# A two-layer hybrid decoder trunk on 8 cores: gate products in two rounded parts, an 18-slot ring, rows by way of DRAM

## The chip, the cores and the metric

The kernel runs on 8 cores of one Trainium2 chip. Each core makes 128 of the 1024 output positions and works alone; nothing is exchanged. The metric is the device time of the slowest core in microseconds (us). TensorE does the products, VectorE and ScalarE the elementwise work, SyncE issues nearly all loads to 16 DMA engines.

## What is computed

Layer 0 is an RG-LRU (eight heads of 128 channels) beside a short gated convolution, layer 1 a pooling mixer. Both stand between an adaLN with shift, scale and gate from the conditioning `c`. Cut to what matters here:

```python
mod = silu(c) @ mod_w[layer] + mod_b[layer]
shift, scale, gate = split(mod, 3)
h = rmsnorm(x, norm_g[layer]) * (1 + scale) + shift
# layer 0
xa, ga, gb_post, gc_pre, v, gb = split(h @ w_in)
xc = causal_dwconv(xa, conv_w, conv_b)              # 4 taps
r = sigmoid(xc_head @ w_a + b_a)                    # 128x128 for each head
i = sigmoid(xc_head @ w_x + b_x)
a = exp(-8 * r * softplus(-lam)); u = sqrt(1 - a*a) * i * xc
ya = linear_scan(a, u)
yb = gb_post * causal_dwconv(gc_pre * v, sc_conv_w)
x = x + gate * (concat(ya * silu(ga), yb * silu(gb)) @ w_out)
# layer 1: pooled differences, a product for each group, gate, w_out; then the final rmsnorm
```

## The kernel before

**Tiles.** Channels lie on the 128 partitions, positions along the free dimension. The scan needs the whole past, so each core computes `xa` and the recurrence for all 1024 positions, and everything else for its own 128 and a halo (143 or 145 columns). All of it is in float32.

**The ring.** Weights of one unit (128 x 1024 floats, 512 KB) go through `ring`, with `RING` = 21 slots. `weight_units` lists the units in order; SyncE issues the load of unit n once unit n - 21 is released, and strictly in that order: while it waits for one slot, no later load is issued. A unit of weights for TensorE is released by its product (`unit_full`), a unit of modulation weights by VectorE's product with accumulation over `c` (`mod_used`). Beside the ring stand `xr` (weights of `xa` of heads 3 to 7), `raw_g` (the two gate matrices of a head) and `w_first` (`xa` of heads 0 to 2).

**The start.** TensorE makes `xa` of heads 0 to 2 from the not yet normalised input (`first_heads`), and VectorE then scales each (`keep_xa`). What the shift adds to them is a constant per channel: 24 products of `w_first` with the shift (`first_shares`, L962), from which ScalarE makes `xa_const` and adds it. `head_step` makes `xa` of heads 3 to 7, eight steps a head; ten steps come ahead of the head loop, the other 30 among the products of heads 0 to 5.

**The head loop.** For head j TensorE runs `gc`, step, `v`, step, `ga`, step, `gbp`, gate product r, step, gate product i, `gb`, step. In heads 6 and 7 there are no steps. The gate products (`gate_product`, L996) take the convolved input `XC[j % 2]` (128 x 1024) once `tap_done` has counted three taps of that head. The banks of the token products alternate, so `v(j)` waits for VectorE to have read `gb(j-1)`. VectorE's turn of the loop is: `gate_b(j-1)`, `gated_input(j-1)`, the copy of `gc`, two taps, `short_input`, the third tap, `restart` and `rooted` of j - 1, the short convolution, the gate with `ga`, the recurrence of j - 1 (`recur`: a product, the scan, a product), the product with `gbp`, and then four late modulation units (heads 0 to 5; none in 6 and 7). ScalarE's turn ends with the sigmoid of `gb`, the first part of the next head's convolution (`convolve`, L461), an exponential and a square root.

**After the heads.** 16 output units (`out0`, L1088), the second layer's input (`pv`, 16 units with 8 late modulation units among them, L1129), its gates (`pg`, L1138), the group products (`grp`, L1152) and the output (`out1`, L1169 to L1171). This last product already is in two rounded parts: ScalarE rounds each unit to `w_hi` (L547), VectorE subtracts (L882), and the same is done to `Y1`; three products stand for one. The gate of layer 1 is turned into a row by two products with ones (`spread(1)`, L1031).

## Time and profile before

| | us |
|---|---|
| median of 3 runs | 383.18 |
| lowest, highest | 383.14, 383.57 |
| profiled execution, own time | 384.32 |
| its span, slowest core | 382.5 |
| spans of the 8 cores | 380.1 to 382.5 |
| TensorE busy | 369.6 (97% of the span) |
| VectorE busy | 250.5 (65%) |
| ScalarE busy | 167.5 (44%) |
| mean DMA rate | 250 GB/s |

The busy shares are means over stages with different limits. The profile gives an f32 product as two records, so 64 records of L996 are 32 products. The chain that ended last names what the end of the kernel waited for at each point; a piece of it is given with its start, its length and, after x, its records. A timeline shows one engine's instructions in order, and in brackets how long the engine was idle ahead of one and what released it.

### The profile page before, as it was taken

How to read it: one execution, taken by the hardware profiler on the slowest of the kernel's cores; microseconds unless marked ns; L12 is line 12 of the kernel's file. 1: busy time of each engine (PE TensorE's matmuls, PEld its weight loads, DVE VectorE, ACT ScalarE, POOL GpSimd, SP SyncE). 2: the span in 40 equal slices, each digit the busy share in tenths (PEclk: the TensorE clock that was granted, in tenths of full speed). 3: DMA queues.
4: the chain of work that ended last, by engine and by line, in shares of the span. 5: the costliest groups of instructions: out<-in, count | busy, mean ns of one | idle time of the engine just before them, and what ended most of it. 6: DMA issues, size and time to landing. Idle time of an engine off the chain costs nothing.

```text
span 382.5 us, 5419 instructions; the slowest of 8 cores (380.1 to 382.5 us)
## 1 busy us (share of the span) xinstructions
PE 369.6 (97%) x2132; PEld 284.7 (74%) x2132; DVE 250.5 (65%) x453; ACT 167.5 (44%) x193; POOL 1.1 (0%) x13
## 2 busy tenths in 40 slices
PE   8999899999999999999999899999999999999992
PEld 8644445557575766767676778999999999999772
DVE  1677899005679597887879599641258852097863
ACT  4446318420573809266372868801151101062751
POOL 1000000000000000000000000000000000000000
PEclk9999999999999999999999999999999999999998
DMA  7999999996197997949994967399949999999201
GB/s 191 307 332 328 334 298 335 335 332 215 42 272 249 217 315 170 314 130 296 332 308 163 275 216 223 109 250 320 267 111 313 331 326 347 326 314 315 84 0 55
DMA packets 27528, 95.62 MB, mean 250 GB/s; under 512 B 3056, under 2 KB 4208, under 8 KB 27504
## 3 DMA queue, kind: packets, MB, share of 16 engines
q1 hardware_dynamic: 27504, 95.29, 80.0%
q8 instruction: 17, 0.28, 0.3%
q14 instruction: 7, 0.06, 0.1%
HBM read 94.75 MB, written 0.52 MB: 249 GB/s over the span
## 4 chain that ended last, share of the span: by engine, by line
PE 81%; DVE 6%; DMA 5%; SPq 5%; ACT 1%; issue 1%; ACTq 0%
PE psum L1016 21%; PE psum L984 18%; PE psum L1088 8%; PE psum L1129 8%; PE psum L1138 7%; PE psum L996 7%; DMA h<-in_x 5%; PE psum L1152 4%; SPq L357 3%; DVE ring L615 2%; PE psum L1171 2%; PE psum L1170 2%; PE psum L1169 2%; DVE h L644 2%; PE psum L962 1%; SPq L359 1%
## 5 line engine op out<-in xcount | busy, mean ns | idle before, releaser
L1016 PEld LDWEIGHTS psum<-h,ring 128*128 128x128 f32 x640 | 82.7, 190 | 17.2 <-issue 15.3
L1016 PE MATMUL psum<-h,ring 128*128 128x143 f32 (+1 forms) x640 | 83.8, 286 | 1.1 <-ACT bufs L471 1.1
L984 PE MATMUL psum<-h,xr 128*128 128x512 f32 x160 | 74.3, 593 | 0.1
L615 DVE SCALAR_TENSOR_TENSOR ring<-ring,c_row 128x1024 f32<-128x1024 f32 x48 | 56.5, 1219 | 4.5 <-DMA ring<-in_mod_first 4.2
L984 PEld LDWEIGHTS psum<-h,xr 128*128 128x128 f32 x160 | 28.5, 190 | 25.6 <-issue 25.6
L943 PE MATMUL psum<-h,w_first 128*128 128x512 f32 x96 | 41.8, 593 | 0.0
L943 PEld LDWEIGHTS psum<-h,w_first 128*128 128x128 f32 x96 | 18.1, 190 | 22.1 <-issue 21.3
L1088 PE MATMUL psum<-y,ring 128*128 128x143 f32 x256 | 32.3, 284 | 0.0
L1088 PEld LDWEIGHTS psum<-y,ring 128*128 128x128 f32 x256 | 31.8, 189 | 0.0
L675 DVE SCALAR_TENSOR_TENSOR bufs<-bufs,params 128x1024 f32<-128x1024 f32 x24 | 30.7, 1281 | 0.6
L1129 PE MATMUL psum<-H,ring 128*128 128x143 f32 (+3 forms) x256 | 30.1, 279 | 0.7 <-ACT H L527 0.7
L1129 PEld LDWEIGHTS psum<-H,ring 128*128 128x128 f32 x256 | 29.9, 190 | 0.9 <-issue 0.9
L996 PE MATMUL psum<-bufs,raw_g 128*128 128x512 f32 x64 | 29.7, 592 | 0.0
L1138 PE MATMUL psum<-H,ring 128*128 128x128 f32 x256 | 28.7, 275 | 0.0
L1138 PEld LDWEIGHTS psum<-H,ring 128*128 128x128 f32 x256 | 28.7, 192 | 0.0
L882 DVE TENSOR_TENSOR ring_lo<-ring,w_hi 128x1024 fp32r<-128x1024 f32 x16 | 19.4, 1223 | 11.8 <-ACT w_hi L547 11.6
L547 ACT ACTIVATE w_hi<-ring 128x1024 fp32r<-128x1024 f32 x16 | 16.9, 1058 | 16.5 <-DMA ring<-in_out 12.2
L492 ACT ACTIVATE bufs<-psum,params 128x1024 f32<-128x1024 f32 x8 | 8.9, 1114 | 30.0 <-PE psum L996 30.0
L996 PEld LDWEIGHTS psum<-bufs,raw_g 128*128 128x128 f32 x64 | 11.6, 190 | 11.5 <-issue 11.5
L717 DVE COPY GC<-psum 128x145 f32<-128x145 f32 x8 | 2.5, 308 | 21.4 <-PE psum L1016 21.4
L826 DVE SCALAR_TENSOR_TENSOR X<-psum,gate,x_tail 128x143 f32<-128x143 f32 x8 | 2.9, 367 | 19.1 <-PE psum L1088 19.1
L1152 PE MATMUL psum<-DIF,ring 128*128 128x128 f32 x128 | 14.5, 275 | 0.0
(137 smaller groups left out, 420.5 us busy)
## 6 DMA issues: line engine op xcount, KB each, us to landing
ring<-in_tok SPq DMA_DIRECT2D x40, 512.0 KB, 15.1
ring<-in_mod_late SPq DMA_DIRECT2D x32, 512.0 KB, 9.2
ring<-in_out SPq DMA_DIRECT2D x32, 512.0 KB, 12.8
ring<-in_mod_first SPq DMA_DIRECT2D x16, 512.0 KB, 18.8
ring<-in_pv SPq DMA_DIRECT2D x16, 512.0 KB, 6.7
ring<-in_pg SPq DMA_DIRECT2D x16, 512.0 KB, 11.3
h<-in_x SPq DMA_DIRECT2D x8, 512.0 KB, 17.7
ring<-in_grp SPq DMA_DIRECT2D x8, 512.0 KB, 15.9
```

Source lines behind the costliest of these rows:

```text
L547: nc.scalar.activation(w_hi[:, n % HI_SLOTS, :], slot(("out1", n)), ACT.Copy).then_inc(w_hi_ready, 1)
L615: nc.vector.scalar_tensor_tensor(out=slot(unit), in0=slot(unit), scalar=1.0, in1=c_row[:, :], op0=ALU.mult, op1=ALU.mult, accum_out=mods[: ...
L675: nc.vector.scalar_tensor_tensor(out=XC[i % 2], in0=XA[i % XA_SLOTS][:, LEAD - back:LEAD - back + S], scalar=par("conv_w", (LEAD - back) * ...
L882: nc.vector.tensor_tensor(rest_of(("out1", n)), slot(("out1", n)), w_hi[:, n % HI_SLOTS, :].bitcast(F32), ALU.subtract)\
L943: ins_ = nc.tensor.matmul(psum[:, 2 * head + half, :], w_first[:, k, head * P:(head + 1) * P], h[:, k, cols], start=k == 0, stop=k == KB - 1)
L984: ins_ = nc.tensor.matmul(psum[:, REST_BANK[i > 0] + half, :], xr[:, i % XR_SLOTS, k * P:(k + 1) * P], h[:, k, cols], start=k == 0, stop=k ...
L996: ins_ = nc.tensor.matmul(psum[:, 2 + 2 * which + half, :], raw_g[:, i % G_SLOTS, at], XC[i % 2][:, cols], start=True, stop=True)
L1016: ins_ = nc.tensor.matmul(psum[:, bank, 0:n], slot(unit)[:, k * P:(k + 1) * P], h[:, k, S - n:], start=k == 0, stop=k == KB - 1)
L1088: ins_ = nc.tensor.matmul(psum[:, OUT_BANK[m], 0:TN], slot(("out0", n))[:, k * P:(k + 1) * P], y0[:, (1 - part) * HEADS + k, :], start=(pa ...
L1129: ins_ = nc.tensor.matmul(psum[:, n % 8, 0:TN - before], slot(unit)[:, k * P:(k + 1) * P], H1[:, k, before:], start=k == 0, stop=k == KB - 1)
L1138: ins_ = nc.tensor.matmul(psum[:, n, m * P:(m + 1) * P], slot(unit)[:, k * P:(k + 1) * P], H1[:, k, HALO:], start=(m, k) == (0, 0), stop=k ...
L1152: ins_ = nc.tensor.matmul(psum[:, GROUPS + n, m * P:(m + 1) * P], slot(unit)[:, at:at + P], DIF[:, GB * GORDER[n] + k, :], start=(m, k) == ...
```

## The change

1. **Gate products in two rounded parts.** ScalarE rounds the convolved input to `xc_hi`, VectorE subtracts it to `xc_lo` (`conv_rest`); the same for the two gate matrices, `g_hi` (`round_gates`) and `g_lo` (`gate_rest`), for head j + 1 during head j. Each half of a gate product is three rounded products instead of one f32 product, and waits for `g_lo_ready` and `xc_lo_ready`.
2. **The constants of heads 0 to 2** come from three new units of the ring, `xa_cols` (the columns of `w_in` turned), which VectorE multiplies by the shift with accumulation. For that the shift must lie along the free dimension on all partitions: ScalarE issues a DMA of it, 1024 single floats, to DRAM (`turned`) and a second one back into `gate_row`, broadcast. `first_shares` goes.
3. **The gate row of layer 1** takes the same way, issued by SyncE among the `grp` units. `spread(1)` goes.
4. **The ring** has 18 slots instead of 21; the 24 late units of the first three parts are spread as 3 for each of the eight heads. Those of heads 6 and 7 are read after the last recurrence.
5. The sums of squares and the first row are read one column block later; the banks of heads 6 and 7 start with 6, 7 instead of 0, 1.

```diff
-RING = 21
+RING = 18
-LATE_AT = {j: range(4 * min(j, 6), 4 * min(j + 1, 6)) for j in range(HEADS)}
+LATE_AT = {j: range(3 * j, 3 * (j + 1)) for j in range(HEADS)}
...
-    TBANK = {op: 6 + n % 2 if op[1] < HEADS - 2 else (6, 7, 0, 1)[n % 4] for n, op in enumerate(TOKEN_OPS)}
+    TBANK = {op: 6 + n % 2 if op[1] < HEADS - 2 else (6, 7, 0, 1)[(n + 2) % 4] for n, op in enumerate(TOKEN_OPS)}
...
+        turned = [nc.dram_tensor(f"turned{n}", [D], F32, kind="Internal").ap() for n in range(2)]
...
+        def column_of(n):
+            return turned[n].rearrange("(k p) -> p k", p=P)
+
+        def row_of(n):
+            return turned[n].rearrange("(a n) -> a n", a=1).broadcast_to([P, D])
...
+                if unit == ("grp", 0):
+                    sp.wait_ge(gate1_ready, 1)
+                    sp.dma_start(column_of(1), gate[:, 1, :], allow_slow_non_contiguous=True).then_inc(gate1_out, 16)
+                if unit == ("grp", 4):
+                    sp.wait_ge(gate1_out, 16)
+                    sp.wait_ge(ya_ready, HEADS)
+                    sp.dma_start(gate_row[:, :], row_of(1)).then_inc(gate_row_in, 16)
...
+            act.wait_ge(shift_ready, 1)
+            act.dma_start(column_of(0), shift[:, 0, :],
+                          allow_slow_non_contiguous=True).then_inc(shift_out, 16)
             for k in range(KB):
                 act.wait_ge(normed, k + 1)
-                act.wait_ge(shift_ready, 1)
+                if k == GB + 1:
+                    act.wait_ge(shift_out, 16)
+                    act.dma_start(gate_row[:, :], row_of(0)).then_inc(shift_row_in, 16)
...
+            def round_gates(i):
+
+                act.wait_ge(*gates_landed(i))
+                if i >= 2:
+                    act.wait_ge(i_full, i - 1)
+                nc.scalar.activation(g_hi[:, i % 2, :], raw_g[:, i % G_SLOTS, :], ACT.Copy).then_inc(g_hi_ready, 1)
...
+                act.wait_ge(tap_done, LEAD * (j + 1))
+                if j:
+                    act.wait_ge(i_full, j)
+                nc.scalar.activation(xc_hi[:, :], XC[j % 2], ACT.Copy).then_inc(xc_hi_ready, 1)
                 act.wait_ge(unit_full, FULL[tok("ga", j)])
...
                 if j + 1 < HEADS:
                     convolve(j + 1)
+                    round_gates(j + 1)
...
+            def gate_rest(i):
+
+                dve.wait_ge(g_hi_ready, i + 1)
+                if i >= 2:
+                    dve.wait_ge(i_full, i - 1)
+                nc.vector.tensor_tensor(g_lo[:, i % 2, :], raw_g[:, i % G_SLOTS, :], g_hi[:, i % 2, :].bitcast(F32),
+                                        ALU.subtract).then_inc(g_lo_ready, 1)
...
+            dve.wait_ge(shift_row_in, 16)
+            for i in range(AHEADS):
+                dve.wait_ge(*landed(("xa_cols", i)))
+                nc.vector.scalar_tensor_tensor(out=slot(("xa_cols", i)), in0=slot(("xa_cols", i)), scalar=1.0,
+                                               in1=gate_row[:, :], op0=ALU.mult, op1=ALU.mult,
+                                               accum_out=xa_const[:, i:i + 1]).then_inc(mod_used, 1)
...
                 short_conv(j)
+                conv_rest(j)
...
-                for n in LATE_AT[j]:
-                    late_modulation(n)
+                if j + 1 < HEADS:
+                    gate_rest(j + 1)
+                if j < HEADS - 2:
+                    for n in LATE_AT[j]:
+                        late_modulation(n)
...
             recur(HEADS - 1)
+            for j in range(HEADS - 2, HEADS):
+                for n in LATE_AT[j]:
+                    late_modulation(n)
...
-                pe.wait_ge(*gates_landed(i))
-                pe.wait_ge(tap_done, (CONV - 1) * (i + 1))
+                pe.wait_ge(g_lo_ready, i + 1)
+                pe.wait_ge(xc_lo_ready, i + 1)
                 for half in range(2):
                     cols = slice(half * HALF, (half + 1) * HALF)
-                    ins_ = nc.tensor.matmul(psum[:, 2 + 2 * which + half, :], raw_g[:, i % G_SLOTS, at],
-                                            XC[i % 2][:, cols], start=True, stop=True)
+                    bank = psum[:, 2 + 2 * which + half, :]
+                    nc.tensor.matmul(bank, g_hi[:, i % 2, at], xc_hi[:, cols], start=True, stop=False)
+                    nc.tensor.matmul(bank, g_lo[:, i % 2, at], xc_hi[:, cols], start=False, stop=False)
+                    ins_ = nc.tensor.matmul(bank, g_hi[:, i % 2, at], xc_lo[:, cols], start=False, stop=True)
```

On VectorE, between head 0 and head 1, this stood in a row before: the gate with `ga` (`SGA`), the product with `gbp`, four late modulation products, the gate with `gb` (`SGB`).

```order
L809 TENSOR_TENSOR SGA<-psum,SIGA 128x143
L814 TENSOR_TENSOR SC<-psum,SC 128x143
L615 SCALAR_TENSOR_TENSOR ring,mods<-ring,c_row 128x1024 x4
L737 TENSOR_TENSOR SGB<-psum,SIGB 128x143
L741 TENSOR_TENSOR y<-SC,SGB 128x143
```

The same place now:

```order
L741 TENSOR_TENSOR xc_lo<-bufs,xc_hi 128x1024
L686 TENSOR_TENSOR bufs<-bufs,masks 128x8x3
L873 TENSOR_TENSOR SGA<-psum,SIGA 128x143
L878 TENSOR_TENSOR SC<-psum,SC 128x143
L733 TENSOR_TENSOR g_lo<-raw_g,g_hi 128x256
L650 SCALAR_TENSOR_TENSOR ring,mods<-ring,c_row 128x1024 x3
L791 TENSOR_TENSOR SGB<-psum,SIGB 128x143
L795 TENSOR_TENSOR y<-SC,SGB 128x143
```

The rest of the next head's gates stands ahead of the late products (three instead of four) and of the gate with `gb`; the rest of the convolved input stands ahead of the gate with `ga`.

On ScalarE, the turn of head 0 now ends and that of head 1 begins like this; `g_hi` is the rounding of the next gates, `xc_hi` that of the convolved input.

```order
L543 ACTIVATE SIGB<-psum 128x143
L484 ACTIVATE bufs<-bufs,params 128x1024
L493 ACTIVATE g_hi<-raw_g 128x256
L552 ACT_TABLE_LOAD
L552 ACTIVATE A<-bufs,c 128x1024
L554 ACT_TABLE_LOAD
L554 ACTIVATE M<-M,cst 128x1024
L501 ACTIVATE bufs<-psum 128x1024
L516 ACTIVATE xc_hi<-bufs 128x1024
```

Before, the same stretch held neither rounding:

```order
L507 ACTIVATE SIGB<-psum 128x143
L461 ACTIVATE bufs<-bufs,params 128x1024
L515 ACT_TABLE_LOAD
L515 ACTIVATE A<-bufs,c 128x1024
L517 ACT_TABLE_LOAD
L517 ACTIVATE M<-M,cst 128x1024
L471 ACTIVATE bufs<-psum 128x1024
```

The rounding of the next gates stands behind the sigmoid of `gb` and the next head's convolution.

On VectorE at the end of the head loop, from the last `rooted` (`rstd_row`) on, now:

```order
L754 TENSOR_TENSOR rstd_row<-rstd_row,M 128x1024
L760 SCALAR_TENSOR_TENSOR rstd_row<-A,rstd_row 128x1024
L763 SCALAR_TENSOR_TENSOR M<-A,rstd_row 128x1024
L766 TENSOR_TENSOR y<-M,SGA 128x143
L650 SCALAR_TENSOR_TENSOR ring,mods<-ring,c_row 128x1024 x6
L701 TENSOR_TENSOR shift<-mods,params 128x8
L896 SCALAR_TENSOR_TENSOR X<-psum,gate,x_tail 128x143 x8
```

Before, `X` followed the last recurrence (`y<-M,SGA`) at once; six late products (L650) now stand between.

## Rows read from the trace of the kernel before

**Rows 1.** The page, chain that ended last: share of each engine.

```profile
PE 81%; DVE 6%; DMA 5%; SPq 5%; ACT 1%; issue 1%; ACTq 0%
```

**Rows 2.** The chain in order of time: start us, us, what.

```profile
43.21 3.42 DVE ring L615 x6
...
69.58 1.78 PE psum L962 x16
...
83.39 1.97 PE psum L1016 x16
...
101.53 1.95 PE psum L1016 x16
...
118.47 1.72 PE psum L996 x4
...
210.84 1.95 PE psum L1016 x16
...
242.32 21.55 PE psum L1088 x176
...
351.71 0.23 PE psum L1169
351.94 0.23 PE psum L1170
352.18 0.24 PE psum L1171
...
362.91 1.72 PE psum L1031 x4
...
375.87 0.70 DVE M L908
```

**Rows 3.** Timeline of VectorE in head 7: start us, us, then the instruction.

```profile
229.53 0.29 DVE L737 TENSOR_TENSOR SGB<-psum,SIGB 128x143 f32<-128x143 f32 x1
...
237.90 0.77 DVE L730 SCALAR_TENSOR_TENSOR SC<-Z,params,SC 128x143 f32<-128x143 f32 x2
```

**Rows 4.** Busy time of PE, PEld, DVE, ACT, POOL; PEclk, DMA share, GB/s; landing of L357.

```profile
296.00:354.00 58.00, 58.00 (x510) 57.54 (x510) 32.40 (x72) 13.64 (x23) 0.00 (x0) 1.00 1.00 326
...
DMA to landing us min/median/max: 3.9/12.8/22.4
```

**Rows 5.** Timeline of ScalarE at the start.

```profile
56.61 6.35 ACT L444 ACTIVATE h<-h,shift 128x1024 f32<-128x1024 f32 x6 [4.13 <-DVE shift L780]
...
79.99 1.02 ACT L471 ACTIVATE bufs<-psum 128x1024 f32<-128x1024 f32 x1 [4.02 <-PE psum L984]
```

**Rows 6.** Timeline of ScalarE at the end of head 0's turn.

```profile
103.51 0.29 ACT L507 ACTIVATE SIGB<-psum 128x143 f32<-128x143 f32 x1 [0.83 <-PE psum L1016]
103.70 1.23 ACT L461 ACTIVATE bufs<-bufs,params 128x1024 f32<-128x1024 f32 x1
```

**Rows 7.** Timeline of VectorE after the third `keep_xa`.

```profile
72.86 0.18 DVE L651 TENSOR_TENSOR bufs<-bufs,masks 128x24 f32<-128x24 f32 x1 [6.14 <-ACT bufs L452]
```

**Rows 8.** DMA issues of the page: count, KB each, us to landing.

```profile
out<-T SPq DMA_DIRECT2D x2, 256.0 KB, 2.3
```

**Rows 9.** Groups by line: shapes, count, busy us, mean ns, idle before.

```profile
L882 DVE TENSOR_TENSOR ring_lo<-ring,w_hi 128x1024 fp32r<-128x1024 f32 x16 | 19.4, 1223 | 11.8 <-ACT w_hi L547 11.6
L547 ACT ACTIVATE w_hi<-ring 128x1024 fp32r<-128x1024 f32 x16 | 16.9, 1058 | 16.5 <-DMA ring<-in_out 12.2 <-PE psum L1171 4.1
...
L560 ACT ACTIVATE Y_hi<-Y 128x512 fp32r<-128x512 f32 x4 | 2.5, 631 | 7.7 <-DVE Y L842 7.7
```

**Rows 10.** Timeline of VectorE, end of the last recurrence.

```profile
252.94 0.31 DVE L712 TENSOR_TENSOR y<-M,SGA 128x143 f32<-128x143 f32 x1
```

**Rows 11.** Timelines of ScalarE and VectorE ahead of the output products.

```profile
333.93 1.06 ACT L547 ACTIVATE w_hi<-ring 128x1024 fp32r<-128x1024 f32 x1 [10.17 <-DMA ring<-in_out]
...
346.29 0.69 DVE L889 TENSOR_TENSOR Y_lo<-Y,Y_hi 128x512 fp32r<-128x512 f32 x1 [0.69 <-ACT Y_hi L560]
```

**Rows 12.** The stretch from 380.0 us to the end, columns as in rows 4.

```profile
380.00:382.50 2.50, 0.00 (x0) 0.00 (x0) 0.00 (x0) 0.00 (x0) 0.00 (x0) 0.50 0.56 210
```

79 lines of the change are left out of this document (40 added, 39 removed).

## The prediction

> **What bounds the kernel now.** I read the chain that ended last first: TensorE holds 81% of it [rows 1]. The pieces of that chain show that from about 58 us to 375.9 us TensorE runs almost without a break: the streams of one head repeat every 21.86 us ((210.84 - 101.53) / 5), and what follows head 7 starts at 242.32 [rows 2]. So until now a microsecond taken from TensorE was a microsecond gained, and the waits of the other engines cost nothing. Two covers are thin, though. In head 7 VectorE runs from the product with the `gb` sigmoid (229.53) to the end of the short convolution (238.67) without idling, 9.14 us [rows 3], while head 7 needs about 13 us of TensorE in all. And in the last third the 16 DMA engines are busy the whole time at 326 GB/s [rows 4]; there the ring's lead is what keeps TensorE fed.
>
> **What TensorE gets back.** One gate half now costs four f32 records, 1.72 us; afterwards it is six rounded products. Such products run at the end of the kernel in 0.23 to 0.24 us, three in 0.70, so a half costs 1.40: 0.32 less, twice a head [rows 2]. The shift's 24 small products go: three batches of 1.8 to 2.0 us, 5.6 in all, and with them waits of up to 2 us around them, since the sum of squares is also read a column block later. The gate row's two products go, 1.72 us and the 0.2 before the next [rows 2]. If TensorE stayed the bound, that would be 5.1 + 7.6 + 1.9 = 14.6 us. Now each term against what takes its place.
>
> **The start.** The product `gc` of head 0 starts at 83.39 and waits for the copy of head 3's input, which ScalarE makes only after the convolution of head 0 and that after the constants. Without the shares TensorE would reach it at about 75.5 (83.39 - 7.6, rounded down). The constants now take this way: shift ready at 56.6 [rows 5], one DMA of 1024 single floats to DRAM, one DMA of 512 KB back, broadcast, then three products with accumulation on VectorE (3.42) [rows 2], the third addition, the convolution (1.23) and the copy (1.02) on ScalarE [rows 5, 6], with small waits 7.6 us. VectorE idles 6.14 us there now [rows 7], so its own share is covered; the two DMAs are not. Call them T: `gc` starts at 56.6 + T + 7.6, and T up to 11.3 is free. No transfer of single floats is in this trace. From below: the shortest landings are 2.3 us for a store and 3.9 us for a 512 KB load, T = 6.2 [rows 4, 8]. From above: 326 GB/s on 16 engines is 0.20 us for a packet of 4 KB; 64 small packets on each engine, each as dear and alternating with as many of the running loads, are 25.7 us, with 2.3 for landing 28, and the load 3.9 + 1.6 for sharing, 5.5: T = 33.5. I take 9 + 5.5 = 14.5, nearer the low end because the payload is 4 KB against 512 KB, but above it because the engines are full then. `gc` starts at 78.7, 4.7 us earlier than before. The Trainium skill (DMA: Bandwidth & Descriptors, Rules for kernel authors) says that a strided last dimension becomes one descriptor per element and should be rearranged. No run yet shows it here; if it holds, the upper half of my interval is likelier, and if small packets were joined, the lower.
>
> **Heads 0 to 7: a new loop through three engines.** Head 0 only saves 0.6, so its `gb` ends at 98.2 instead of 103.48. From head 1 on, the order decides. On VectorE the rest of the next head's gate weights (`gate_rest(j+1)`) stands ahead of the late modulation products and of `gate_b(j)`. It needs `round_gates(j+1)` of ScalarE, which stands behind the `gb` sigmoid and the next convolution. So VectorE, which used to do the late products in TensorE's shadow before `gb` was ready, now waits for `gb` first. Counted from the end of `gb(j-1)`: the sigmoid, then the convolution from 0.22 to 1.45 [rows 6]; rounding 256 columns, 0.42 (an estimate on the line through 1.06 for 1024 and 0.63 for 512) [rows 9]; its rest on VectorE about as much, 2.3; three late products, 3.42, to 5.7 [rows 2]; then the unbroken stretch of 9.14 [rows 3] to 14.9; then `conv_rest`, 1.22 [rows 9], to 16.2. Before, the gate product stood 15.0 after that point (118.47 - 103.48) [rows 2]. `v(j)` also has to wait for its bank until `gate_b(j-1)` has run, which falls inside the same delay. Behind the gate product stand 2.8 + 1.72 + 1.95 = 6.5 us, so the period is 22.7 instead of 21.86, and slower by 0.84 instead of faster by 0.64. Five heads take 113.75 with the extra small operations of two modulation parts: `gb(5)` ends at 211.9 (before 212.79).
> Heads 6 and 7 have no steps of the later heads' input between the products, so nothing covers the loop. Head 6: 16.65 + 2.8 + 1.95 = 21.4. Head 7, without late products ahead: 12.8 + 4.75 = 17.55. Together 38.95 against 29.53 before (242.32 - 212.79). `gb(7)` ends at 250.9: 8.5 us later than before.
>
> **After the heads: the ring is held.** Six late units (18 to 23) sit in the ring among the units of heads 6 and 7, but VectorE now reads them only after the last recurrence. That ends 10.9 us after `gb(7)` (253.25 - 242.32) [rows 10]; unit 18 is free at 12.15. With 18 slots its slot is that of the seventh output unit, `out0` 6. SyncE issues in order, so it stands at that unit, and with it every later load. TensorE wants it 11.8 us after `gb(7)`, six units of 1.96 [rows 2]; it lands at 12.15 + 3.9 = 16.05, a wait of 4.3. Worse, the ring has no lead afterwards. From this unit to `out1` 0 there are 60 more transfers (9 `out0`, 24 of the pool input with late units, 16 gate, 8 group, 2 rows, 1): at 326 GB/s 1.61 us each, 96.5 us [rows 4]. The scattered store of the gate is in the same queue: 0 to 12.9 us of the engines' time by the same bounds as above, taken as 3, in line with T. `out1` 0 is there 115.6 after `gb(7)`; before it was at 333.93 - 242.32 = 91.6. From its rounding to the first ready rest of Y1 pass 13.05 us (346.98 - 333.93) [rows 11], to 128.6; that had 4.7 us to spare before (351.71). Then 24.1 us of products less 1.9 for the row, 0.4 for the units rounded late [rows 2], and 6.65 to the end of the span: 157.9 against 140.2, so 17.7 later.
>
> **TensorE's clock.** In this trace it is granted in full until after the last product; it is at 0.50 (1.2 GHz) in the last stretch, when TensorE has idled since 375.9 [rows 12]. A wait of some 12 us ahead of the output products will do the same. The products after it then take twice as long for a while; between 0 and 6 us, taken as 3.
>
> **Sum.** 250.9 + 157.9 + 3 = 411.7 of span, against 382.5. The profiled execution took 384.32 with its span of 382.5, 1.8 around it, and lay 1.1 above the median of 383.18: 411.7 + 1.8 - 1.1 = 412.4.
>
> **The rivals.**
> (a) TensorE stays the bound, and the result is faster. Place: the gate products of heads 1 to 7 and the six held units. If the loop closed within 15.0 us, `gb(7)` would end at 98.2 + 106.1 + 27.2 = 231.5 (five periods and the last two heads, each less the 0.64 of its gate halves, and head 6 without today's wait of 1.1), and if the ring kept its lead, 138.3 us would follow: 370. It needs both; it decides at `out1` 0 landing no later than 96 us after `gb(7)` and at 15.0 us for the loop. For it: TensorE is the bound today in every head. Against it: the 9.14 us without idling, and 326 GB/s with all engines busy.
> (b) Only one of the two losses appears. Loop hidden but ring held: 231.5 + 157.9 + 0.7 = 390. Loop real but ring not felt: 250.9 + 138.3 + 0.7 = 390.
> (c) The way through DRAM is dear: T = 33.5 and 12.9 us in the second place give 19 + 9.9 more, 441; half of that, 427.
> (d) The clock falls at each long wait, the 4 to 5 us ahead of the gate products of heads 6 and 7 too. The 4.75 us behind each would at most double: 9.5 more, 422. The Trainium skill (TensorE: Matmul & The Clock Gate, Why this matters for your kernels) advises against idle gaps between bursts for this reason; the last stretch of this trace agrees with its direction.
> That the change would not do what it says I exclude as a cause: weights and columns are rounded ahead, and the shares are gone.
>
> **How the numbers follow.** Forecast 412, between 403 (T and the store at their low ends, no loss of clock) and 421: 0.50. (a) 0.06. (b) 0.14. (c) 0.14. (d) 0.14. Nothing measurable, by mechanisms that cancel: 0.02. About 0.2% is what a measurement can tell from no change. Faster 0.06, same 0.02, slower 0.92. The range runs from just below (b) to the middle of (c), 388 to 431, and leaves out (a), the rest and the dear part of (c), together 0.18.
>
> **What would show it.** Right: gate products of heads 1 to 5 released by VectorE's `conv_rest`, `gb` to `gb` in 22.7; waits of 4 to 5 us in heads 6 and 7; VectorE idle until ScalarE has rounded the next gates; SyncE waiting on VectorE for some 10 us before `out0` 6 and TensorE for 4 us on its landing; full DMA from there to the end; some 12 us idle on TensorE before the output products. Wrong: heads at 21.2 us, `gc` of head 0 later than 85, or output products that follow the group products at once.

## The result and the profile after

The changed kernel takes 465.1 us (median of 4 runs, 464.03 to 483.04) against 383.16 us before in the same runs: the ratio is 1.214, 95% interval 1.210 to 1.218. The forecast was 412.4, the range 388 to 431. The 483.04 is a disturbed execution, in which two cores ran at a mean clock of 0.82 and took some 4% longer than the rest; the ratios leave such executions out.

The profiled execution took 464.65 with a span of 462.9 on core 2 (the cores: 455.7 to 462.9). The page, chain that ended last, by engine and then by line (as [rows 1]):

```profile
PE 53%; DVE 21%; DMA 13%; issue 7%; ACT 5%; POOL 0%; DVEq 0%; ACTq 0%; POOLq 0%
PE psum L1185 8%; PE psum L1012 7%; PE psum L1194 7%; DMA turned<-shift 7%; PE psum L1144 5%; PE psum L1074 5%; DVE ring L650 5%; DMA ring<-in_out 4%; PE psum L1040 4%; PE psum L1104 2%; DMA gate_row<-turned 2%; PE psum L1053 2%; PE psum L1225 2%; DVE bufs L713 2%; DVE xc_lo L741 2%
```

TensorE held 81% of the chain and now holds 53%. One transfer of 4 KB, `turned<-shift`, has 7% for itself. DMA issues of core 2: KB each, us to landing (before, no transfer of single floats existed):

```profile
gate_row<-turned ACTq DMA_DIRECT2D x1, 512.0 KB, 10.4
gate_row<-turned SPq DMA_DIRECT2D x1, 512.0 KB, 9.5
turned<-shift ACTq DMA_DIRECT2D x1, 4.0 KB, 30.6
turned<-gate SPq DMA_DIRECT2D x1, 4.0 KB, 31.6
```

T of the prediction is 30.6 + 10.4 = 41 us, taken as 14.5; 56.6 + 41 + 7.6 gives 105.2 for `gc` of head 0, and it starts at 103.5. The store of the shift takes 30.6 to 32.9 us on the eight cores, that of the gate 20.6 to 31.6. The timeline of TensorE on core 2 shows what waits for it, and the later places (start us, us, instruction, idle ahead and its releaser; it answers to [rows 2, 11]):

```profile
87.83 11.21 PE L1040 MATMUL psum<-h,xr 128*128 128x512 f32 x20 [21.47 <-ACT h L469]
103.54 4.23 PE L1074 MATMUL psum<-h,ring 128*128 128x145 f32 x16 [4.50 <-ACT bufs L501]
...
277.66 0.77 PE L1053 MATMUL psum<-xc_hi,g_hi 128*128 128x512 f32 x1 [4.85 <-DVE xc_lo L741]
...
282.92 2.53 PE L1074 MATMUL psum<-h,ring 128*128 128x143 f32 x16
...
300.96 13.29 PE L1144 MATMUL psum<-y,ring 128*128 128x143 f32 x80 [1.91 <-DMA ring<-in_out]
...
331.34 35.66 PE L1185 MATMUL psum<-H,ring 128*128 128x143 f32 x256 [0.36 <-ACT H L564]
...
430.08 0.77 PE L1225 MATMUL psum<-w_hi,Y_hi 128*128 128x512 f32 x1 [11.88 <-DVE Y_lo L958]
```

In ScalarE's queue the issue of the row load stands behind the landing of the store, and the last three additions of the shift (`h`, L469) stand behind that issue; TensorE waits 21.47 us for the first of these, then 4.50 for a copy, and `gc` of head 0 starts at 103.54. The gate products of head 7 wait 4.85 us, and from their start to `gb` they take 5.26 us (277.66 to 282.92) where 2.8 were priced: the last six rounded products take 2.56 us of it, with 1.40 as the price. The output products wait 11.88.

Groups of the page (busy us, mean ns, idle before with its releaser):

```profile
L1053 PE MATMUL psum<-xc_hi,g_hi 128*128 128x512 f32 x32 | 17.1, 534 | 10.8 <-DVE xc_lo L741 10.8
L733 DVE TENSOR_TENSOR g_lo<-raw_g,g_hi 128x256 fp32r<-128x256 f32 x8 | 3.4, 426 | 37.8 <-ACT g_hi L493 37.8
...
L847 DVE SCALAR_TENSOR_TENSOR ring<-ring,gate_row 128x1024 f32<-128x1024 f32 x3 | 3.5, 1223 | 30.9 <-DMA gate_row<-turned 30.9
```

VectorE stands 37.8 us in all in front of `gate_rest`, as foreseen. The same core in stretches, columns as in [rows 4, 12] (busy us of PE, PEld, DVE, ACT, POOL; granted clock, DMA share, GB/s):

```profile
58.00:88.00 30.00, 8.53 (x21) 3.59 (x20) 7.80 (x7) 4.73 (x6) 0.00 (x0) 0.68 0.96 169
103.00:108.00 5.00, 4.46 (x17) 4.37 (x18) 0.61 (x2) 0.80 (x2) 0.00 (x0) 0.50 0.91 310
124.00:240.00 116.00, 108.73 (x565) 79.48 (x564) 90.44 (x151) 65.77 (x69) 0.00 (x0) 1.00 0.63 189
260.00:286.00 26.00, 21.15 (x121) 19.23 (x120) 17.27 (x27) 16.47 (x18) 0.00 (x0) 0.81 0.04 15
286.00:301.00 15.00, 13.09 (x93) 12.85 (x91) 11.74 (x19) 4.65 (x4) 0.00 (x0) 0.83 0.17 39
331.00:367.00 36.00, 35.66 (x258) 35.69 (x259) 22.32 (x42) 8.87 (x26) 0.00 (x0) 0.81 1.00 332
367.00:384.00 17.00, 17.00 (x129) 17.00 (x129) 3.44 (x8) 0.88 (x2) 0.00 (x0) 0.81 1.03 261
384.00:401.00 17.00, 17.00 (x130) 17.00 (x129) 1.13 (x4) 0.60 (x1) 0.00 (x0) 0.81 0.84 114
```

Parts of these stretches on core 2, and then core 0 of the same execution:

```profile
250.00:252.00 2.00, 2.00 (x10) 2.00 (x10) 1.97 (x3) 0.00 (x0) 0.00 (x0) 0.50 1.04 307
279.00:283.00 4.00, 4.00 (x11) 3.06 (x10) 2.71 (x3) 2.26 (x2) 0.00 (x0) 0.50 0.00 0
288.00:300.00 12.00, 11.05 (x76) 10.80 (x74) 9.10 (x14) 2.67 (x3) 0.00 (x0) 0.81 0.12 37
```

```profile
286.00:301.00 15.00, 12.42 (x102) 12.20 (x100) 10.72 (x17) 5.15 (x5) 0.00 (x0) 1.00 0.00 0
331.00:367.00 36.00, 35.83 (x309) 35.82 (x310) 24.46 (x45) 8.97 (x27) 0.00 (x0) 1.00 1.00 330
```

Three things stand here. While single floats go to DRAM (58 to 88, 367 to 401) the DMA engines are busy and move 169, 261 and 114 GB/s; with the store of the shift undone the first stretch has 303, with that of the gate undone the other two have 340 and 329 (first two experiments, core 4). From 260 to 301 almost nothing is loaded, because the ring is held.

And the clock moves in two ways. Behind the waits of TensorE it is granted at 0.50 (1.2 GHz) for 2 to 5 us and then in full again: after 2.76 us at 248.2, after 2.40 at 258.4 and after 4.85 at 277.7. The 0.81 of 260 to 286 is the mean of such a stretch and of full clock. From 288 on core 2 is at a level between the two, 0.81, and so are cores 3, 6 and 7. Cores 0, 1, 4 and 5 are at 1.00 there. The two kinds end together: 462.9, 461.7, 462.5 and 461.9 us at 0.81, 462.1, 455.7, 462.0 and 461.9 at 1.00; the first `w_hi` comes at 415.1 to 416.4 on the first four and at 411.2 to 417.2 on the others. So behind the heads the loads hide the 0.81.

Against the prediction's milestones, in us of span. The two columns on the right are runs explained below: both ways through DRAM undone, and the changed kernel itself, both with TensorE kept busy in its waits.

| | before | predicted | after | DRAM undone, filled | after, filled |
|---|---|---|---|---|---|
| `gc` of head 0 starts | 83.4 | 78.7 | 103.5 | 84.0 | 106.9 |
| `gb(7)` ends | 242.3 | 250.9 | 285.5 | 259.7 | 284.2 |
| first `w_hi` of `out1` | 333.9 | 366.5 | 416.4 | 372.0 | 414.4 |
| output products start | 351.7 | 379.5 | 430.1 | 386.5 | 427.4 |
| end of the span | 382.5 | 411.7 | 462.9 | 419.1 | 458.2 |

The miss of 51 us in span is 24.8 at the start, 9.7 in the heads (181.9 against 172.2 from `gc` of head 0 to `gb(7)`) and 16.5 behind them (177.4 against 157.9 + 3). From the start of the output products to the end of the span 32.2 us were predicted and 32.8 measured.

### The profile page after: what moved, and what is told of

Read it like the earlier page. It is cut to its first block, busy times and chain, and to the rows that moved or that the text cites. A ratio compares the mean times of both kernels' runs of the same rounds, so it can differ in the third digit from the quotient of the medians.

```text
span 462.9 us, 5428 instructions; the slowest of 8 cores (455.7 to 462.9 us)
## 1 busy us (share of the span) xinstructions
PE 396.9 (86%) x2112; PEld 317.7 (69%) x2112; DVE 263.1 (57%) x467; ACT 177.2 (38%) x207; POOL 1.1 (0%) x13
## 2 busy tenths in 40 slices
DMA packets 30328, 98.25 MB, mean 212 GB/s; under 512 B 5216, under 2 KB 6368, under 8 KB 30304
## 4 chain that ended last, share of the span: by engine, by line
PE 53%; DVE 21%; DMA 13%; issue 7%; ACT 5%; POOL 0%; DVEq 0%; ACTq 0%; POOLq 0%
PE psum L1185 8%; PE psum L1012 7%; PE psum L1194 7%; DMA turned<-shift 7%; PE psum L1144 5%; PE psum L1074 5%; DVE ring L650 5%; DMA ring<-in_out 4%; PE psum L1040 4%; PE psum L1104 2%; DMA gate_row<-turned 2%; PE psum L1053 2%; PE psum L1225 2%; DVE bufs L713 2%; DVE xc_lo L741 2%
## 5 line engine op out<-in xcount | busy, mean ns | idle before, releaser
L1074 PE MATMUL psum<-h,ring 128*128 128x143 f32 (+1 forms) x640 | 89.1, 296 | 11.0 <-DVE SGB L791 6.5
L650 DVE SCALAR_TENSOR_TENSOR ring<-ring,c_row 128x1024 f32<-128x1024 f32 x48 | 56.8, 1221 | 2.8 <-DMA ring<-in_mod_first 2.7
L1144 PE MATMUL psum<-y,ring 128*128 128x143 f32 x256 | 39.7, 325 | 1.9 <-DMA ring<-in_out 1.9
L1144 PEld LDWEIGHTS psum<-y,ring 128*128 128x128 f32 x256 | 38.8, 226 | 2.2 <-DMA ring<-in_out 2.2
L951 DVE TENSOR_TENSOR ring_lo<-ring,w_hi 128x1024 fp32r<-128x1024 f32 x16 | 18.9, 1220 | 32.9 <-ACT w_hi L584 32.8
L1185 PE MATMUL psum<-H,ring 128*128 128x143 f32 (+3 forms) x256 | 35.7, 313 | 0.4 <-ACT H L564 0.4
L1185 PEld LDWEIGHTS psum<-H,ring 128*128 128x128 f32 x256 | 35.5, 222 | 0.5 <-issue 0.5
L1194 PE MATMUL psum<-H,ring 128*128 128x128 f32 x256 | 34.3, 307 | 0.0
L1194 PEld LDWEIGHTS psum<-H,ring 128*128 128x128 f32 x256 | 34.2, 223 | 0.0
L584 ACT ACTIVATE w_hi<-ring 128x1024 fp32r<-128x1024 f32 x16 | 16.5, 1053 | 35.9 <-DMA ring<-in_out 33.5
L1053 PE MATMUL psum<-xc_hi,g_hi 128*128 128x512 f32 x32 | 17.1, 534 | 10.8 <-DVE xc_lo L741 10.8
L733 DVE TENSOR_TENSOR g_lo<-raw_g,g_hi 128x256 fp32r<-128x256 f32 x8 | 3.4, 426 | 37.8 <-ACT g_hi L493 37.8
L1225 PE MATMUL psum<-w_hi,Y_hi 128*128 128x512 f32 x32 | 14.2, 445 | 11.9 <-DVE Y_lo L958 11.9
L516 ACT ACTIVATE xc_hi<-bufs 128x1024 fp32r<-128x1024 f32 x8 | 8.5, 1058 | 40.4 <-DVE bufs L713 40.4
L469 ACT ACTIVATE h<-h,shift 128x1024 f32<-128x1024 f32 x8 | 8.5, 1138 | 29.4 <-DMA turned<-shift 25.3
## 6 DMA issues: line engine op xcount, KB each, us to landing
ring<-in_out SPq DMA_DIRECT2D x32, 512.0 KB, 14.3
ring<-in_mod_first SPq DMA_DIRECT2D x16, 512.0 KB, 18.2
```

Source lines behind the costliest of these rows:

```text
L584: nc.scalar.activation(w_hi[:, n % HI_SLOTS, :], slot(("out1", n)), ACT.Copy).then_inc(w_hi_ready, 1)
L650: nc.vector.scalar_tensor_tensor(out=slot(unit), in0=slot(unit), scalar=1.0, in1=c_row[:, :], op0=ALU.mult, op1=ALU.mult, accum_out=mods[: ...
L951: nc.vector.tensor_tensor(rest_of(("out1", n)), slot(("out1", n)), w_hi[:, n % HI_SLOTS, :].bitcast(F32), ALU.subtract)\
L1053: nc.tensor.matmul(bank, g_hi[:, i % 2, at], xc_hi[:, cols], start=True, stop=False)
L1074: ins_ = nc.tensor.matmul(psum[:, bank, 0:n], slot(unit)[:, k * P:(k + 1) * P], h[:, k, S - n:], start=k == 0, stop=k == KB - 1)
L1144: ins_ = nc.tensor.matmul(psum[:, OUT_BANK[m], 0:TN], slot(("out0", n))[:, k * P:(k + 1) * P], y0[:, (1 - part) * HEADS + k, :], start=(pa ...
```

## The experiments

### One part undone at a time

The constants of heads 0 to 2 by TensorE again:

```diff
-            act.dma_start(column_of(0), shift[:, 0, :],
-                          allow_slow_non_contiguous=True).then_inc(shift_out, 16)
...
             for k in range(KB):
                 head_step()
+                if k < AHEADS * KB // SHARES:
+                    first_shares(k)
```

> The changed kernel with its part 2 undone: the constants of heads 0 to 2 come from TensorE's 24 small products again, the shift doesn't go through DRAM. My theory: the way through DRAM holds gc of head 0 until 103.5 us; without it gc starts at 81 to 83, and the half clock behind the wait goes too. Later stages are counted from there, so the whole kernel gains 21 to 25 us: 440 to 444 against 465. Rival: the later stages hang on loads that don't move with it, so a part is given back: 450 to 460.

Measured: 442.94 us, ratio 1.154 (1.151 to 1.157), 22 us less, as expected; `gc` starts at 84.4 on core 4. The gate row by TensorE again:

```diff
-                    sp.dma_start(column_of(1), gate[:, 1, :], allow_slow_non_contiguous=True).then_inc(gate1_out, 16)
...
+                    if (half, n) == (0, 3):
+                        spread(1)
```

> The changed kernel with its part 3 undone: the gate row by two products with ones again, no store of single floats and no row load in SyncE's queue. My theory: the store holds the queue behind group unit 4 and halves the load rate; without it the first output unit lands at 395 to 402 instead of 416, and the output products follow the group products (about 418 on the cores with the lower clock) instead of starting at 430: 452 to 457. Rival: the ring's lost lead alone makes the wait and the store little: 462 to 466.

Measured: 450.8 us, 1.174 (1.168 to 1.181), 14.3 less; `w_hi` of the first `out1` starts at 401.39 instead of 416.44. That is 15.1 us for a store that the prediction took as 3 (the eight cores have 396.2 to 401.4 against 411.2 to 417.2). The output products still wait, 9.0 us on core 4; what the held ring does there comes below. Then the rest of the next gates put behind `gated_input`:

```diff
-                if j + 1 < HEADS:
-                    gate_rest(j + 1)
...
                     gated_input(j - 1)
+                    gate_rest(j)
```

> The changed kernel, with the rest of the next head's gates moved on VectorE from ahead of the late modulation products to behind the gated input of the head before; nothing else. My theory: the loop through TensorE, ScalarE and VectorE closes 2 us earlier in heads 1 to 7, period 21.2 to 21.5 instead of 23.0, and the waits ahead of the gate products of heads 6 and 7 shrink from 4.5 to under 3 us, so that the clock stays up: 445 to 452. Rival: the loop is set by the rounding of the convolved input, not by the gates' rest, or the ring gives the gain back: 460 to 465.

Measured: 454.01 us, 1.183 (1.178 to 1.188), 11 less, between the two expectations. Waits of this kernel on core 4, of VectorE and of TensorE (us in total, times, longest):

```profile
DVE g_lo L733 <- ACT g_hi L493: 3.5, 1, 3.5
...
PE psum L1052 <- DVE xc_lo L741: 6.3, 2, 3.4
...
PE psum L1193 <- DMA ring<-in_pg: 10.9, 3, 5.0
```

VectorE's wait is gone (37.8 before this edit) and so is TensorE's in heads 1 to 5; what is left stands in heads 6 and 7, with 3.4 us at most where under 3 was expected. From head 2 to head 5 `conv_rest` now follows itself in 21.2 us instead of 22.8 to 23.9. But TensorE, earlier now, meets the loads in `pg`: 10.9 us. The loop as the prediction told it is confirmed, and so is that the loads bind behind it.

### Why the store of 4 KB takes 31 us

Two stores put where hardly any load runs: first the same 1024 single floats, then the same bytes as 128 pieces of 32 B.

```diff
+                if unit == ("out0", 6):
+                    sp.wait_ge(yb_ready, HEADS - 1)
+                    sp.dma_start(column_of(0), gate[:, 0, :], allow_slow_non_contiguous=True).then_inc(probe_in, 16)
+                    sp.wait_ge(probe_in, 16)
+                    sp.dma_start(spare_row.rearrange("(p k) -> p k", k=KB), gate[:, 0, :]).then_inc(probe_in, 16)
+                    sp.wait_ge(probe_in, 32)
```

> The changed kernel with two extra stores from SyncE in the stretch in which its queue stands still anyway (behind the sixth output unit, no loads running): first the 1024 single floats to DRAM, then, when that has landed, the same 4 KB as 128 pieces of 32 bytes. The total time should stay at 464 to 466. Theory A, a single float costs an engine about as much as a 4 KB packet by itself (64 x 0.23 us): the first store lands after 15 to 18 us. Theory B, it is dear only because it alternates with running loads: 3 to 6 us. The store in 32-byte pieces lands after 2 to 4 us by both.

Measured: 467.62 us (one run). SyncE's queue and the landing of the pieces, on core 2 and then on core 3:

```profile
270.20 0.39 SPq L375 DMA_DIRECT2D turned<-gate  x1
289.23 0.34 SPq L377 DMA_DIRECT2D spare_row<-gate  x1
```

```profile
spare_row<-gate SPq DMA_DIRECT2D x1, 4.0 KB, 1.7
```

```profile
269.39 0.39 SPq L375 DMA_DIRECT2D turned<-gate  x1
278.08 0.34 SPq L377 DMA_DIRECT2D spare_row<-gate  x1
```

```profile
spare_row<-gate SPq DMA_DIRECT2D x1, 4.0 KB, 11.5
```

The second store is issued when the first has landed. So 1024 floats took 19.0 us on core 2 with hardly a load beside them, and on the others 17.0, 11.7, 8.7, 12.4, 15.5, 18.2 and 8.9 (cores 0, 1 and 3 to 7). That is 9 to 19 us, above the 3 to 6 of theory B on every core and within or above theory A's 15 to 18 on four. The same 4 KB in pieces of 32 B took 1.6 to 2.9 us on four cores and 4.9 to 11.5 on the other four, which issued them first. All eight cores issued their floats within 3 us of each other, and on all of them the second store landed between 287 and 291. It looks as if the stores of the eight cores share something, and as if the floats of some cores held up the pieces of others. No run has one core store alone, so what a float costs by itself stays open; core 3 puts it at 8.7 / 64 = 0.14 us on its engine or less.

Beside loads the floats of the shift take 31 us. The Trainium skill (DMA: Bandwidth & Descriptors, Rules for kernel authors) says that a strided last dimension becomes one descriptor per element and is to be rearranged. The traces agree: the changed kernel moves 5216 packets under 512 B, and with the shift in 128 pieces, the next kernel, 4320, which is 896 = 1024 - 128 fewer. This is the same store in the place where it matters, with the columns of `w_in` laid out to match:

```diff
         def column_of(n):
+            if n == 0:
+                return turned[n].rearrange("(p k) -> p k", k=KB)
```

> The changed kernel; the shift is stored as 128 pieces of 32 bytes instead of 1024 of 4 bytes, and the three units of columns are laid out in that order. My theory: the number of pieces sets the time of the store (0.45 us for each of 64 on an engine beside running loads); 8 on an engine land after 4 to 7 us, the row load stays at about 10, gc of head 0 starts at 80 to 83 instead of 103.5: 441 to 446. Rival: most of the 31 us is waiting behind loads whatever the number: 455 to 465.

Measured: 453.84 us (two runs, 450.85 and 456.83). On core 3 the DMA issue, and then TensorE:

```profile
turned<-shift ACTq DMA_DIRECT2D x1, 4.0 KB, 6.9
```

```profile
80.02 4.24 PE L1076 MATMUL psum<-h,ring 128*128 128x145 f32 x16 [4.93 <-ACT bufs L503]
```

The step is confirmed on all eight cores (6.7 to 7.0 us for the store, `gc` of head 0 at 79.0 to 80.9, expected 80 to 83): the number of pieces sets the store's time. The total is not: on cores 2 to 7 the granted clock is 0.81 from 88 to 92 us on, and they end at 446 to 449, while cores 0 and 1, which come to 0.81 only at 262 to 264, end at 436.0 and 437.8. In the other execution cores 4 to 7 end at 434.4 to 437.4. So where the clock stayed up the gain is a little above the first theory's.

### The ring

Before, with three late units a head and the last six behind the last recurrence:

```diff
-LATE_AT = {j: range(4 * min(j, 6), 4 * min(j + 1, 6)) for j in range(HEADS)}
+LATE_AT = {j: range(3 * j, 3 * (j + 1)) for j in range(HEADS)}
```

> The kernel before (21 slots, f32 gate products, no DRAM) with one change: three late units for each head, those of heads 6 and 7 read after the last recurrence. My theory: the ring is held at output unit 9 until 12.2 us after the last gb; it then takes 56 transfers of 1.61 us to the first unit of the output product, which lands 106 us after gb instead of 92, with 4.7 us to spare: 391 to 395. Rival: TensorE has enough lead, or the loads catch up: 382.5 to 384.

Measured: 399.39 us, 1.041 (1.037 to 1.044): 15.5 dearer, 4 above the expectation. In and behind the wait below the clock is at 0.50, until about 4 us into the products, on every core; the expectation left that out. Core 1, ScalarE's first rounding of an `out1` unit, and TensorE's longest wait:

```profile
348.52 1.06 ACT L547 ACTIVATE w_hi<-ring 128x1024 fp32r<-128x1024 f32 x1 [24.08 <-DMA ring<-in_out]
```

```profile
PE psum L1173 <- DVE Y_lo L893: 9.7, 1, 9.7
```

The held ring alone makes the wait ahead of the output products. Before with 18 slots and nothing else (`RING = 21` to `RING = 18`):

> The kernel before with 18 slots instead of 21, nothing else. My theory: the lead is three units shorter from the pool input on, 4.8 us, which just eats the 4.7 us that the output product has to spare: 383 to 385. Rival: the ring's size is a large part of what the change lost: 388 to 395.

Measured: 383.7 us, 1.001 (0.998 to 1.003). The three slots cost nothing; the six units that hold theirs do.

### The rounded gate products alone, and the clock

Only part 1 of the change in all eight heads, with 18 slots, the late units as before (four in each of heads 0 to 5) and `gate_rest` at the place of the third experiment; both ways through DRAM undone:

```diff
-LATE_AT = {j: range(3 * j, 3 * (j + 1)) for j in range(HEADS)}
+LATE_AT = {j: range(4 * min(j, 6), 4 * min(j + 1, 6)) for j in range(HEADS)}
```

> The changed kernel with everything undone but the rounded gate products (all eight heads), the 18 slots and the small reorderings: shares and gate row on TensorE, four late units for each of heads 0 to 5, the gates' rest behind the gated input. My theory: heads 0 to 5 gain 0.6 each and the start 1.7, and heads 6 and 7, where nothing covers the rest of the convolved input, lose 4 to 5: 381 to 386. Rival: heads 0 to 5 wait for that rest as well: 390 to 400.

Measured: 412.24 us, 1.074 (1.069 to 1.079), 28 us above the kernel before and beyond both. TensorE's two waits ahead of the gate products of heads 6 and 7, and core 4 in stretches:

```profile
222.53 0.52 PE L1047 MATMUL psum<-xc_hi,g_hi 128*128 128x512 f32 x1 [2.85 <-DVE xc_lo L729]
...
240.32 0.76 PE L1047 MATMUL psum<-xc_hi,g_hi 128*128 128x512 f32 x1 [2.55 <-DVE xc_lo L729]
```

```profile
124.00:218.00 94.00, 94.00 (x517) 71.79 (x516) 86.11 (x146) 60.33 (x63) 0.00 (x0) 1.00 0.77 231
223.00:226.00 3.00, 3.00 (x9) 2.32 (x8) 2.97 (x2) 0.77 (x1) 0.00 (x0) 0.50 0.73 285
234.00:238.00 4.00, 3.77 (x26) 3.52 (x25) 3.86 (x9) 3.40 (x4) 0.00 (x0) 0.81 0.80 226
250.00:350.00 100.00, 99.42 (x709) 98.99 (x708) 38.54 (x79) 16.03 (x42) 0.00 (x0) 0.81 0.84 263
```

After the first wait the clock is at 0.50 for some 3 us, then at 1.00 for 4 to 8, and from between 228 and 236 us on at 0.81 with TensorE running densely; after the second wait it is at 0.50 once more and then at 0.81 for 150 us. All eight cores show this, and on all of them it is back at 1.00 between 392 and 396, before TensorE's work ends. The half speed costs little: gate products that take 2.8 us at full clock took 4.42 and 4.38 here. Two more kernels test whether the waits are the cause. Heads 6 and 7 with plain f32 gate products (their rest is ready early, nothing waits):

```diff
+                if i >= ROUNDED:
+                    pe.wait_ge(*gates_landed(i))
+                    pe.wait_ge(tap_done, (CONV - 1) * (i + 1))
```

> The same, but the gate products of heads 6 and 7 stay in f32 on the convolved input itself. My theory: the gain of heads 0 to 5 and of the start stays, with the 1.1 us wait ahead of head 6, and the loss of heads 6 and 7 goes: 375 to 379, faster than both kernels. Rival: the 18 slots or VectorE's fuller turn take it back: 382 to 386.

Measured: 381.28 us, ratio 0.993 (0.991 to 0.995): 2.6 us below the kernel before, a gain of 0.7%, smaller than the 375 to 379 expected. Six heads at the 0.64 that the prediction gave each are 3.8. And the eight rounded heads once more, with 16 products of ones in each of the two waits:

```diff
+                if which == 0 and i >= 6:
+                    for _ in range(16):
+                        nc.tensor.matmul(psum[:, 2, 0:P], ones[:, :], ones[:, :], start=True, stop=True)
```

> The kernel of e7_gates_only with 16 extra products of ones by ones on TensorE (128 x 128, about 0.25 us each, into a bank that the gate product then overwrites) ahead of the gate products of heads 6 and 7, where it otherwise idles. Same waits on VectorE, same loads. Theory A, the clock: TensorE is granted 0.81 from head 7 to the end in e7 because it idled for 2.9 us there; kept busy it stays at 1.00 and the kernel ends like e8 plus the two waits: 384 to 390. Theory B, the rounded products of heads 6 and 7 themselves, or the loads, cost the time: 408 to 414.

Measured: 386.98 us, 1.010 (1.008 to 1.013). The stretch behind head 7, of core 0 of the kernel with six rounded heads and of core 1 of the filled one:

```profile
250.00:350.00 100.00, 98.96 (x845) 98.18 (x845) 46.45 (x100) 22.09 (x48) 0.00 (x0) 1.00 0.93 302
```

```profile
250.00:350.00 100.00, 98.96 (x851) 98.54 (x850) 46.61 (x90) 20.73 (x46) 0.00 (x0) 1.00 0.92 294
```

The fillers compute nothing and save 25 us: they stand where TensorE otherwise idles for under 3 us. In 100 us it gets through 850 records instead of 709. This kernel ran on another chip than the one without fillers; it is a chip on which later kernels, below, show 0.81 too. All four executions of either kernel agree within 1 us. The Trainium skill (TensorE: Matmul & The Clock Gate, Seeing it yourself) tells of a level of 13/16 once three cores of a die run dense matmuls. The traces agree with the level (0.81). They do not agree with the condition: with TensorE dense on all eight cores, four were at 1.00 and four at 0.81 in one execution of the changed kernel, and in the trace of before TensorE is dense on eight cores and granted 1.00 until its last products. The page also says that operands of ones do not bring it; no run here tells whether fillers of other data would have served as well. Nor is a wait enough: the changed kernel with its shares, its gate row or its order undone, and the one with the two probing stores, wait as long or longer in heads 6 and 7 (up to 4.9 us), three of them also over 20 us at the start, and their traces show 0.50 behind the waits and no lasting 0.81 on any core. These four ran on yet another chip, so the chip may have a part in it.

### The clock in the changed kernel

Fillers of the same kind (18 each) ahead of heads 6 and 7 of the changed kernel, and, in another kernel, four late units in each of heads 0 to 5:

> The changed kernel with 18 such extra products ahead of the gate products of heads 6 and 7. Theory A: the clock stays at 1.00 through head 7, which ends 5 to 8 us earlier; the wait for output unit 6 is not covered and may bring the clock down there. Since the loads set the time behind that point, the kernel gains about as much as head 7: 456 to 461 against 465. Theory B, idling has no part in it: 464 to 467.

Measured: 478.06 us, 1.246 (1.242 to 1.250), outside both. Cores 1 and 2 between 124 and 250 us:

```profile
124.00:250.00 126.00, 115.95 (x602) 85.82 (x601) 99.11 (x167) 73.07 (x76) 0.00 (x0) 0.99 0.61 188
```

```profile
124.00:250.00 126.00, 126.00 (x556) 93.00 (x555) 87.63 (x149) 65.63 (x68) 0.00 (x0) 0.81 0.57 174
```

Here cores 2 to 5 are at 0.81 from 112 to 116 us on, some 25 us behind the long wait at the start and ahead of any filler, and end at 472 to 476; the other four end at 453 to 459.

```diff
-LATE_AT = {j: range(3 * j, 3 * (j + 1)) for j in range(HEADS)}
+LATE_AT = {j: range(4 * min(j, 6), 4 * min(j + 1, 6)) for j in range(HEADS)}
```

> The changed kernel with the late units back at four for each of heads 0 to 5, so that none waits for the end of the last recurrence. My theory: heads 1 to 6 get 1.1 us longer each (7 in all), and the ring isn't held: no wait at output unit 6 and full lead, which gives back what the missing lead costs. With TensorE's clock at 0.81 from head 7 on, as in e7, it ends at 452 to 460; if the clock stays up, at 434 to 442. Rival: the store of the gate in SyncE's queue sets the tail anyway: 466 to 474.

Measured: 472.96 us, 1.233 (1.229 to 1.236). It lies in the rival's range, but not by the rival's reason alone: six cores had been at 0.81 since 114 to 116 us, and the other two since about 296 (means 0.82 to 0.88). Neither run prices its edit. In the trace of the changed kernel itself this early fall does not show.

So two of the last three kernels fill the waits. First, without fillers, both ways through DRAM undone together:

> The changed kernel with both ways through DRAM undone together: the constants of heads 0 to 2 by the 24 small products with the shift again, and the gate row of layer 1 by two products with ones again. Left in: rounded gate products in all heads, 3 late units a head, 18 slots, the new order on VectorE. Theory A, the two losses lie in different stretches (the start, and the loads behind the gate store) and add: 465.1 - 22.2 - 14.3 = 428.6, between 424 and 433, with gc of head 0 at 82 to 86 us. Rival B, both hit the same limit in the end, the loads of the last third: what one gives back the other does not give again, 435 to 443.

Measured: 432.9 us, 1.128 (1.125 to 1.131): 32 less than the changed kernel, against 22 + 14 = 36 one at a time, and the traces of those two had no lasting 0.81. `gc` of head 0 starts at 84.15. Here cores 0 to 5 are at 0.81 from about 265 us on and end at 425.7 to 430.7; cores 6 and 7 come to it only at about 398 and end at 423.5 and 420.9. The same with fillers ahead of heads 6 and 7 and of the output products:

```diff
+                if not half:
+                    for _ in range(36):
+                        nc.tensor.matmul(psum[:, 0, 0:P], ones[:, :], ones[:, :], start=True, stop=True)
```

> As the run with both ways through DRAM undone, and TensorE is kept busy with products of ones (4.2 us of them ahead of the gate products of heads 6 and 7 each, 8.4 us ahead of the output products), so that it never idles for more than about 2 us. Their results are overwritten. Theory A, TensorE's clock then stays at 1.00 and the loads bind behind head 7 in any case: 5 to 10 us less than without the fillers, 419 to 425. Rival B, the lower clock was what made the last third long: 12 us or more less, 405 to 416. Rival C, the clock falls all the same or the fillers cost what they save: within 4 us of the run without.

Measured: 420.08 us, 1.095 (1.092 to 1.098). Core 2, TensorE, then ScalarE:

```profile
275.24 12.91 PE L1144 MATMUL psum<-y,ring 128*128 128x143 f32 x80 [3.81 <-DMA ring<-in_out]
...
386.54 0.47 PE L1225 MATMUL psum<-w_hi,Y_hi 128*128 128x512 f32 x1 [2.27 <-DVE Y_lo L940]
```

```profile
372.04 1.06 ACT L572 ACTIVATE w_hi<-ring 128x1024 fp32r<-128x1024 f32 x1 [23.76 <-DMA ring<-in_out]
```

This is the prediction's tail without its DRAM store: a wait of 3.81 for `out0` 6 (predicted 4.3) and the first `w_hi` 112.4 us behind `gb(7)` (predicted 115.6 - 3 = 112.6). No core shows a lasting 0.81 (means 0.978 to 0.987). Last, the changed kernel itself with every long wait filled:

```diff
+                if (i, k) == (0, 4):
+                    pe.wait_ge(xa_kept, 2)
+                    for _ in range(88):
+                        nc.tensor.matmul(psum[:, 2, 0:P], ones[:, :], ones[:, :], start=True, stop=True)
```

> The changed kernel itself, with products of ones in every long wait of TensorE: 88 (20.5 us) in the wait for the constants at the start, 19 (4.4 us) ahead of gc of head 0, 18 ahead of the gate products of heads 6 and 7 each, 48 (11.2 us) ahead of the output products. Their results are overwritten. Theory A, the clock stays at 1.00 on all cores, but in the last third cores at 1.00 and at 0.81 already ended together because both wait for loads, so only the half-speed stretches come back: 452 to 459. Rival B, the clock is the main part of what the prediction missed: 438 to 448. Rival C, no gain: 462 to 470.

Measured: 461.33 us, 1.205 (1.202 to 1.209), a gain of 3.8, less than was expected (452 to 459) and far from the rival's 438 to 448. The clock is 1.00 in 124 to 240 us on all cores, 0.93 to 0.96 to 286, 0.79 to 1.00 to 301 and 0.97 to 1.00 to 366; only cores 0 and 1 come to 0.81, at 402 to 404. TensorE on core 3:

```profile
326.82 30.10 PE L1194 MATMUL psum<-H,ring 128*128 128x143 f32 x256 [0.71 <-ACT H L564]
356.76 26.96 PE L1203 MATMUL psum<-H,ring 128*128 128x128 f32 x240
387.36 3.78 PE L1203 MATMUL psum<-H,ring 128*128 128x128 f32 x16 [3.64 <-DMA ring<-in_pg]
...
397.69 10.19 PE L1217 MATMUL psum<-DIF,ring 128*128 128x128 f32 x64 [3.22 <-DMA ring<-in_grp]
```

`pv` takes 30.10 instead of 35.66, as it does on core 0 of the changed kernel, and the gain is lost in waits for loads right behind; the first `w_hi` comes at 414.42 against 416.44. In the changed kernel the 0.81 behind the heads is hidden by loads. Without the two stores it is not: filling the waits is worth 432.9 - 420.1 = 12.8, of which the cores side by side above put roughly half on the 0.81 (428.8 and 422.2 in the middle) and leave the rest to half speed behind waits.

Where the 82 us went, going by the two kernels with filled waits: 420.1 - 383.2 = 36.9 for the order, the late units and the held ring, less what the rounded products give (fillers and some half speed included), 461.3 - 420.1 = 41.2 for the two ways through DRAM, 3.8 for what the fillers save of the clock.

## Why the prediction was wrong, step by step

- **What TensorE gets back**: not refuted, and of no use in this kernel, as the forecast had it. With six rounded heads and no wait it is visible, 2.6 us where the prediction's 0.64 a head gives 3.8.
- **The start: this step failed.** The prediction took "9 + 5.5 = 14.5" for the store of 1024 floats and the row load, with an upper end of 33.5; they took 41. The upper end priced a float like a 4 KB packet of a load, 0.20 us on its engine, with one such packet between any two, so 0.40; beside loads it was 30.6 / 64 = 0.48. The lower half of the range supposed that 4 KB is little work, and the number of pieces decides. The row load took 10.4 instead of 5.5. The way itself (7.6 us behind the row, VectorE's and ScalarE's part) was near. This is 24.8 of the 51 us, and the prediction's own sign of being wrong, `gc` of head 0 later than 85, is met.
- **Heads 1 to 5**: mechanism right, predicted period 22.7, measured (257.05 - 141.00) / 5 = 23.2 between `conv_rest` of head 1 and of head 6. **Heads 6 and 7**: waits of 2.4 and 4.85 us where 4 to 5 in each were told, and 2.8 for the bank of the first products of head 6. From `gc` of head 0 to `gb(7)` 172.2 were predicted; with the waits filled and no DRAM way it is 175.7, in the changed kernel 181.9: 3.5 for the loop, and 6.2 that go with the half speed behind the waits, which the sum put at nothing in this stretch.
- **After the heads: the ring was right, the store in SyncE's queue failed.** The held slots gave the wait and the 112 us as worked out, in the kernel without the stores. The scattered store, "taken as 3" with an end at 12.9, cost 15.1 in the second experiment; the first `w_hi` came 131.0 behind `gb(7)` instead of 115.6. That is 15.4 of the 16.5.
- **TensorE's clock: right behind the output wait, left out in the heads, and one level short.** It knew one loss, half speed for a while behind a wait, "between 0 and 6 us, taken as 3", and there it was near (32.8 us to the end against 32.2). It put nothing on the shorter waits of the heads, where 6.2 us went. And the runs show a second loss, a lasting 0.81: together with half speed it is worth 25 us in the kernel with rounded gates alone and 12.8 with the DRAM ways undone. In the changed kernel four cores had it behind the heads and ended with the four that had not. That the sum did not miss more there is luck: the loads covered a loss that it did not know.
- **The sum.** Rival (c), DRAM dear, was the right case with its top at 441; it needed 41 in place of 33.5 and 15 in place of 12.9. Rival (d) was right that the waits ahead of heads 6 and 7 bring half speed, as the rows above show, and did not know the lasting 0.81. Rival (b) fell, as both of its losses are there, the loop shown by the third experiment and the held ring by the late units moved in the kernel before. Rival (a) fell: the loop did not close within 15.0 and the ring lost its lead. That the result would be slower, and by which chain, held.

## What to carry to other kernels

Count a DMA of 4-byte pieces by its pieces and not by its bytes (here 21 to 33 us for 1024 of them beside loads, 9 to 19 without), with the loads beside it slowed for as long; transpose on an engine or make the pieces longer. Before giving an operation more preparation on other engines, ask at which heads or tiles nothing is left to cover it, and leave those as they were: six of eight gained 2.6 us, eight of eight lost 28. A wait of under 3 us on a TensorE that is otherwise full can cost several times its length (5.4 us in two waits, 25 us), which only the granted clock of the stretches behind it shows; read it in stretches short enough not to average half speed with full speed, and on more than one core.
